# Seven half-block products in the second feed-forward network, with four down lots

**Profiler page.** One profiled execution on the slowest core, in us unless ns is written; L12 is line 12 of the kernel. 1 busy time (PEld: TensorE's weight loads), 2 busy tenths in 40 slices (PEclk: granted clock), 3 DMA queues, 4 the chain that ended last, 5 costly groups with the idle time before them and its releaser, 6 DMA issues.

```text
span 2406.9 us, 43404 instructions
## 1 busy us (share of the span) xinstructions
PE 2354.3 (98%) x18393; PEld 2232.4 (93%) x18393; DVE 1571.9 (65%) x2156; ACT 916.8 (38%) x1297; POOL 460.9 (19%) x566
## 2 busy tenths in 40 slices
PE   8999999999999999999999999999999999999999
PEld 7999999999899999999999999988555699999998
DVE  7956955577655444458956957832788876666654
ACT  5533534443433222235524533234444433222222
POOL 0201200123001102001201230001211113444442
PEclk9999999999999999999999999999999999999999
DMA  4333334332125534333333352322444556988974
GB/s 133 105 109 90 100 90 137 90 84 78 49 63 153 154 109 143 108 97 106 105 98 88 112 100 75 96 71 59 158 158 158 171 162 228 294 294 297 297 243 160
DMA packets 445918, 326.20 MB, mean 136 GB/s; under 512 B 15994, under 2 KB 393126, under 8 KB 445582
## 3 DMA queue, kind: packets, MB, share of 16 engines
q1 hardware_dynamic: 425624, 273.33, 38.7%
q0 software_dynamic: 13232, 42.10, 4.9%
q10 hardware_dynamic: 6896, 8.44, 1.0%
HBM read 278.95 MB, written 44.99 MB: 135 GB/s over the span
## 4 chain that ended last, share of the span: by engine, by line
PE 84%; DVE 8%; DMA 3%; ACT 2%; issue 2%; POOL 0%; SPq 0%; DVEq 0%; ACTq 0%; POOLq 0%
PE ps L2603 56%; PE ps L2696 16%; PE ps L3234 3%; DMA m_c_ring<-in_state_mlstm_C 2%; PE ps L3026 2%; DVE m_qcs L2366 1%; PE ps L2839 1%; PE ps L3160 1%; PE ps L2898 1%; DVE m_acc L2366 1%; DVE m_rstd L1577 1%; DMA m_w_raw<-in_ffn_w_gate 1%; PE ps L3206 1%; PE ps L3147 0%; DVE m_tmp L2379 0%
## 5 line engine op out<-in xcount | busy, mean ns | idle before, releaser
L2603 PE MATMUL ps<-m_n_hi,m_w_hi 128*128 128x260 f32 x2432 | 494.5, 285 | 6.0 <-DVE m_w_lo L1562 5.3
L2603 PE MATMUL ps<-m_n_hi,m_w_lo 128*128 128x260 f32 x2432 | 491.1, 284 | 0.0
L2603 PE MATMUL ps<-m_n_lo,m_w_hi 128*128 128x260 f32 x2432 | 490.2, 283 | 0.0
L1562 DVE TENSOR_TENSOR m_w_lo<-m_w_raw,m_w_hi 128x1024 fp32r<-128x1024 f32 (+1 forms) x226 | 304.8, 1349 | 254.8 <-ACT m_w_hi L837 159.0
L2603 PEld LDWEIGHTS ps<-m_n_hi,m_w_hi 128*128 128x128 f32 x2432 | 376.5, 189 | 9.3 <-issue 5.9
L2603 PEld LDWEIGHTS ps<-m_n_hi,m_w_lo 128*128 128x128 f32 x2432 | 375.9, 189 | 0.0
L2603 PEld LDWEIGHTS ps<-m_n_lo,m_w_hi 128*128 128x128 f32 x2432 | 375.2, 189 | 0.0
L837 ACT ACTIVATE m_w_hi<-m_w_raw 128x1024 fp32r<-128x1024 f32 (+1 forms) x194 | 214.1, 1104 | 189.3 <-PE ps L2603 178.5
L2603 PE MATMUL ps<-m_fh_hi,m_w_lo 128*128 128x260 f32 x1056 | 212.7, 283 | 0.0
L2603 PE MATMUL ps<-m_fh_hi,m_w_hi 128*128 128x260 f32 x1056 | 212.6, 283 | 0.0
L2603 PE MATMUL ps<-m_fh_lo,m_w_hi 128*128 128x260 f32 x1056 | 212.2, 282 | 0.0
(11 more groups left out here) (514 smaller groups left out, 4608.0 us busy)
## 6 DMA issues: line engine op xcount, KB each, us to landing
m_w_raw<-in_ffn_w_down SPq DMA_DIRECT2D x64, 704.0 KB, 4.6
m_c_ring<-in_state_mlstm_C SPq DMA_DIRECT2D x128, 256.0 KB, 3.6
m_u_ring<-in_state_mlstm_C SPq DMA_DIRECT2D x128, 256.0 KB, 5.8
out_C_s<-m_u_ring POOLq DMA_DIRECT2D x128, 256.0 KB, 5.4
m_w_raw<-in_ffn_w_gate SPq DMA_DIRECT2D x47, 512.0 KB, 4.9
m_w_raw<-in_ffn_w_up SPq DMA_DIRECT2D x47, 512.0 KB, 4.9
m_w_raw<-in_ev_w_in SPq DMA_DIRECT2D x32, 512.0 KB, 4.0
m_w_raw<-in_ml_w_in SPq DMA_DIRECT2D x32, 512.0 KB, 4.0
```

The costliest lines, as they stand in the source:

```text
L1562: v.tensor_tensor(w_lo[:, j % 2, 0:kt * P], w_raw[:, j % 2, 0:kt * P], w_hi[:, j % 2, 0:kt * P].bitcast(F32), ALU.subtract).then_inc(S("w_ ...
L2603: last = mm(out[:, t, :], w[:, j % 2, c], r[:, k0 + k, t * HT:(t + 1) * HT], start=start and k == 0 and n == 0, stop=stop and k == kt - 1 ...
```

**Starting point.**

- time, median of 3 runs: 2408.9 us (2404.7 to 2409.19)
- profiled execution: its own time, its span: 2408.7 us, 2406.9 us
- TensorE matmul busy: 2354.3 us, 98%
- VectorE busy: 1571.9 us, 65%
- ScalarE busy: 916.8 us, 38%
- GpSimd busy: 460.9 us, 19%
- chain that ended last: TensorE 84%, VectorE 8%, DMA 3%

**Task.**

```python
D_MODEL, D_FF = 1024, 2816
def swiglu(x, wg, wu, wd):
    return (jax.nn.silu(x @ wg) * (x @ wu)) @ wd
for layer in range(DEPTH):
    x = x + 0.5 * swiglu(rmsnorm(x, ng[0]), ...)
    ...
    y, sr, sh = even_mixer(...)        # layer 0; odd_mixer in layer 1
    x = x + y
    x = x + 0.5 * swiglu(rmsnorm(x, ng[2]), ...)
# sample states of the even mixer: S_new = decay * S + k v^T, one 128x128 matrix
# for each of 8 samples, 4 heads and 2 kinds (retention, HGRN2)
```

**Modification.** FFN 1 takes the form of FFN 2: one plain tile (two products), then 21 blocks of seven half-block products. Its hidden tiles come in four lots that end at 5, 10, 15 and 22, each followed by eight down steps of 5, 5, 5 and 7 tiles; FFNs 0 and 2 keep 11 and 11. It has buffers of its own for token sums, weight sums, split weights, hidden tiles and raw weights (`sm_*`, `m_lot`, `fm_*`, `raw_m`). Its token operands are made at the eight steps of the mixer's output projection ahead of it. In its last lot VectorE makes the low part of FFN 2's operand tile k at down step k+1 rather than k. The 16 state updates move from the gate and up products to down steps of the first three lots, over three slots rather than four.

```diff
-STG = (0, 2)
-NPS = (3, 1)
+NPS = (3, 1, 1)
+LOTS = ((0, 11, 22), (0, 5, 10, 15, 22), (0, 11, 22))
...
+        E_IN_DOWN = ((0, 1, 3, 4, 6), (0, 1, 3, 4, 6), (0, 1, 3, 4, 5, 6))
+        E_DOWN = {w: m for m, w in enumerate((c, d) for c in range(3) for d in E_IN_DOWN[c])}
+        ER = 3
...
# SyncE's queue
+            def even_load(m):
+                r, b, i = m // NS, m % NS, m % ER
...
+                if m >= ER:
+                    sp.wait_ge(S(f"u_kept{i}"), 16 * (m // ER))
+                sp.dma_start(e_upd[:, i, :]..., a[("state_ret", "state_hgrn")[r]][b, 0]...)
+                sp.dma_start(e_upd[:, ER + i, :], e_scr[r, b:b + 1, :].to_broadcast([P, NH * P]))
...
-                for c in range(2):
+                for c in range(NLOT[q]):
...
+                        if q == 1 and b == FIRST[1][0] + 1:
+                            for m in range(ER):
+                                even_load(m)
...
                     for d in range(KD):
+                        load(DN[q] + KD * c + d, d % 2, wv[:, LOTS[q][c]:LOTS[q][c + 1], ...], lot_tiles(q, c), d < 2)
+                        if c + 1 < NLOT[q] and d == 1:
+                            raw_load(FIRST[q][c + 1], wg, wu)
+                        if q == 1 and (c, d) in E_DOWN and E_DOWN[(c, d)] >= ER:
+                            even_load(E_DOWN[(c, d)])
...
# GpSimd
+            for c in range(NLOT[1]):
+                for b in range(FIRST[1][c] + min(c, 1), LAST[1][c] + 1):
+                    weight_sums(b)
+                    if b == FIRST[1][-1] + 1:
+                        keep_state(2 * NS - 1)
+                for d in range(KD):
+                    if (c, d) in E_DOWN:
+                        even_step(E_DOWN[(c, d)])   # new_value(m), then keep_state(m - 1)
+                if c + 1 < NLOT[1]:
+                    weight_sums(FIRST[1][c + 1])
...
# VectorE, down steps
-                        down_out(c, d, u, X_R[q] + KD * c, xs)
+                        down_out(q, c, d)
+                        if q == 1 and (c, d) in E_DOWN:
+                            new_state(E_DOWN[(c, d)])
+                        if last and q == 1:
+                            if d + 1 == KD:
+                                lo(u + 2, 1, KD)
+                            for k in ([d - 1] if d else []) + ([d] if d + 1 == KD else []):
+                                n_low_s(2, k)
+                                acc_add(xs, k, k % 2)
+                                if k in (2, 4, 6):
+                                    token_low(2, k // 2 - 1)
+                                if k in (1, 3, 5):
+                                    token_sums(2, k // 2)
...
# TensorE
-            ffn_plain()
-            third_tiles()
-            ffn_s(1)
+            for q in (1, 2):
+                third_tiles(q)
+                ffn_s(q)
```

More of the change, by code:

```diff
@@ L190, in hybrid_trunk @@
         late_at = (s_at, cur[0] - 4 * T * 4)
-        bs = [[place(f"bs{q}{i}", [P, 4, HT], at=at) for i, at in enumerate((stage_at, late_at)[q])] for q in range(2)]
-        ts = [[place(f"ts{q}{i}", [P, 4, HT], at=at + 2 * T * 4) for i, at in enumerate((stage_at, late_at)[q])] for q in range(2)]
         assert late_at[1] >= b12_at + NT * T * 4
+        bs, ts = ([], [], []), ([], [], [])
+        for q, places in ((0, stage_at), (2, late_at)):
+            for i, at in enumerate(places):
+                bs[q].append(place(f"bs{q}{i}", [P, 4, HT], at=at))
+                ts[q].append(place(f"ts{q}{i}", [P, 4, HT], at=at + 2 * T * 4))
         early_at = stage_at[0] - 4 * DM * 4
@@ L201, in hybrid_trunk @@
         z = place("z", [P, KD, T], at=n_at)
+        tile_at = h_at + 28 * T * 4
+        sm_hi = place("sm_hi", [P, NT, 7, HT], F32R, at=n_at)
+        sm_lo = place("sm_lo", [P, NT, 7, HT], F32R, at=tile_at)
+        raw_m_at = tile_at + 7 * NT * HT * 4
+        raw_m = place("raw_m", [P, 4 * NT * P], at=raw_m_at)
+        ring_at = raw_m_at + 4 * NT * P * 4
+        e_upd = place("e_upd", [P, 6, DH], at=ring_at)
+        mid_lots = 7
+        fm_at = tile_at - 2 * mid_lots * T * 4
+        fm_hi = place("fm_hi", [P, mid_lots, T], F32R, at=fm_at)
+        fm_lo = place("fm_lo", [P, mid_lots, T], F32R, at=fm_at + mid_lots * T * 4)
+        sum_at = n_at + 7 * NT * HT * 4
+        sm_sum = place("sm_sum", [P, 4 * NT * P], at=sum_at)
+        m_lot = []
+        for i in range(2):
+            at = sum_at + 4 * NT * P * 4 + i * 2 * 3 * NT * P * 4
+            m_lot.append((place(f"m_hi{i}", [P, 3 * NT * P], F32R, at=at), place(f"m_lo{i}", [P, 3 * NT * P], F32R, at=at + 3 * NT * P * 4)))
+        assert sum_at + 4 * NT * P * 4 + 4 * 3 * NT * P * 4 <= fm_at
+        for i in range(2):
+            bs[1].append(place(f"bs1{i}", [P, 4, HT], at=h_at + 4 * T * 4 + i * 2 * T * 4))
+            ts[1].append(place(f"ts1{i}", [P, 4, HT], at=h_at + 12 * T * 4 + i * 2 * T * 4))
+        bm_hi = place("bm_hi", [P, NT, HT], F32R, at=h_at + 16 * T * 4)
+        bm_lo = place("bm_lo", [P, NT, HT], F32R, at=h_at + 18 * T * 4)
+        S_HI, S_LO = (s_hi, sm_hi, s_hi), (s_lo, sm_lo, s_lo)
+        B12_HI, B12_LO = (b12_hi, bm_hi, b12_hi), (b12_lo, bm_lo, b12_lo)
+        F_HI, F_LO = (fh_hi, fm_hi, fh_hi), (fh_lo, fm_lo, fh_lo)
+        SUM, A_OF = (s_sum, sm_sum, s_sum), (a_lot, m_lot, a_lot)
+        RAW = [(w_raw[:, :, :].rearrange("p a b -> p (a b)")[:, 0:4 * NT * P], r[:, :]) for r in (raw_b, raw_m, raw_b)]
         cur[0] = h_at
@@ L436, in multiplied @@
             return reach("c_qk", 3 * (n // 4) + n % 4) if n % 4 else reach("c_fa", n // 4 + 1)
[L438 to L445, removed]
+        E_IN_DOWN = ((0, 1, 3, 4, 6), (0, 1, 3, 4, 6), (0, 1, 3, 4, 5, 6))
+        E_DOWN = {w: m for m, w in enumerate((c, d) for c in range(3) for d in E_IN_DOWN[c])}
+        ER = 3
+        assert len(E_DOWN) == 2 * NS
+        e_uses = [len(range(i, 2 * NS, ER)) for i in range(ER)]
+        slot_base = lambda i: (64 + 16 * e_uses[i] if i < ER else 64) if i < 4 else 16 * e_uses[i - 4] if i - 4 < ER else 0
+        kept_base = lambda i: 16 * e_uses[i] if i < ER else 0
         X_STAGE = {"dn0": 1, "out_e": 2, "dn1": 3, "dn2": 4, "out_o": 5, "dn3": 6}
@@ L662, in weight_sums @@
             def weight_sums(b):
-                n = NT * P
-                a21, a22, a11 = (raw_of[raw_set(b)][:, i * n:(i + 1) * n] for i in range(3))
-                s2, s1 = (s_sum[:, i * n:(i + 1) * n] for i in range(2))
+                n, q = NT * P, BLOCKS[b][0]
+                a21, a22, a11 = (raw_of(b)[raw_set(b)][:, i * n:(i + 1) * n] for i in range(3))
+                s2, s1 = (SUM[q][:, i * n:(i + 1) * n] for i in range(2))
                 if b:
@@ L857, in n_high_s @@
                 act.wait_ge(S("x_add"), KD * NORM_S[q] + k + 1)
-                if q and k == 0:
+                if q == 2 and k == 0:
                     act.wait_ge(S("e_new"), 2 * NS)
-                    for i in range(4):
-                        act.wait_ge(S(f"u_kept{i}"), 64)
+                    for i in range(ER):
+                        act.wait_ge(S(f"u_kept{i}"), kept_base(i))
                 if k % 2:
-                    nc.scalar.activation(s_hi[:, k // 2, 1:3, :], two(x[:, k, :]), ACT.Copy, scale=g).then_inc(S("xn_hi"), 1)
+                    nc.scalar.activation(S_HI[q][:, k // 2, 1:3, :], two(x[:, k, :]), ACT.Copy, scale=g).then_inc(S("xn_hi"), 1)
                 else:
-                    nc.scalar.activation(s_hi[:, k // 2, 0, :], x[:, k, 0:HT], ACT.Copy, scale=g)
-                    nc.scalar.activation(b12_hi[:, k // 2, :], x[:, k, HT:T], ACT.Copy, scale=g).then_inc(S("xn_hi"), 1)
+                    nc.scalar.activation(S_HI[q][:, k // 2, 0, :], x[:, k, 0:HT], ACT.Copy, scale=g)
+                    nc.scalar.activation(B12_HI[q][:, k // 2, :], x[:, k, HT:T], ACT.Copy, scale=g).then_inc(S("xn_hi"), 1)
             def first_high(u):
@@ L978, in first_tiles, with third_tiles @@
                 h_high(1)
-            def third_tiles():
-                token_high(1, 3)
-                norm_root(NORM_S[1], by_rstd)
-                a_high(FIRST[1][0])
-                b_high(FIRST[1][0])
+            def third_tiles(q):
+                token_high(q, 3)
+                norm_root(NORM_S[q], by_rstd)
+                a_high(FIRST[q][0])
+                b_high(FIRST[q][0])
             def ffn_s(q):
-                for c in range(2):
+                for c in range(NLOT[q]):
                     for b in range(FIRST[q][c], LAST[q][c] + 1):
@@ L1015, in ffn_s @@
                             dn_high(q, c, d + 2)
-                        if c == 0:
+                        if c + 1 < NLOT[q]:
                             if d == 2:
-                                a_high(FIRST[q][1])
+                                a_high(FIRST[q][c + 1])
                             continue
                         if d + 1 == KD:
-                            hi(DN[q] + 2 * KD, 0, KD)
-                        xs = X_STAGE[f"dn{STG[q]}"]
```

(154 more changed lines are left out.)

243 lines of the change are left out of this document (89 added, 154 removed).

**After the run.** The kernel now needs 0.58% more time.

The changed kernel took 2,420.1 us (median of 5, 2,418.5 to 2,426.4), beside 2,408.1 us for the kernel before: a ratio of 1.0058, with a 95% interval of 1.0045 to 1.0071. (Ratios here are estimated from all runs together and need not equal the quotient of two medians.) It is slower by about 12 us, by the medians, where I forecast 18 us faster.

What follows compares the result with a forecast made beforehand. TensorE was taken to set the end: 30.1 - 3.2 - 2.75 - 3 - 2 - 3 = 16 us saved, likeliest about 18 as some costs overlap. Predicted 2,391 us, between 2,380 and 2,405.

Steps and rivals of the forecast that it cites:

- the late operands: At the third FFN's start: operands come a down step later, so that start worsens, put at 3 us by estimate.
- The removed matmuls: In the second FFN's gate and up products: 252 fewer matmuls on TensorE, saving 30.1 us.
- The blocks and their start: In the second FFN: 21 blocks with slower matmuls lose 3.2 us; their start leaves TensorE idle 2.75 us.
- The updates: In the second FFN's down steps: VectorE's update passes, loads and stores through three slots cause 3 us of stalls.
- the strongest way to a slower kernel: In the down steps: 13 update loads hold the in-order queue, stopping TensorE; 33 us come back, 2,424 us; slower 0.08.
- The changes of lot: In the second FFN: two more changes of lot may cost 1 us each, as VectorE is 40.80 of 50 us busy.

**Why the prediction was wrong.**

**The main cause.** The 16 sample state updates, moved into the short down steps, gave back more than half of the 30 us that the half-block products take off TensorE. With the updates left out the kernel took 2,402.4 us, 3.8 us less than the kernel before, where the change as it is takes 12.0 us more; by the stages, the second FFN lasts 369.0 us without them and 388.5 us with them, 19.5 us. Even then the kernel would have fallen short of the 18 us that I forecast; the late operands below took most of the rest. In the kernel before the updates cost nothing that the profile shows, as its plain products left VectorE less than half busy.

**The removed matmuls: right.** I forecast 252 fewer, 30.1 us. The profile counts 18,393 matmuls before and 18,141 after.

**The blocks and their start: right.** I allowed 3.2 us for slower matmuls in the blocks and 2.75 us for their start. Without the updates the 21 blocks took 216.1 us where 1,764 matmuls at 0.1196 us, the pace of a stretch in which TensorE is never idle, are 211.0, a loss of 5.1 us; the plain tile ahead of them lost less than 1 us more.

**The updates: the step that failed.** I allowed 3 us of stalls for them, and they cost 19.5 us. I had the strongest way to a slower kernel in words (13 loads that hold the in-order queue, 33 us) and gave slower a chance of 0.08. It should have been the main case: 2.8 us of VectorE's passes and the split of a weight tile nearly fill a step of 3.6 us, which I had written myself, and the ring needs a load, a GpSimd pass, a VectorE pass and a store in turn. The runs show three layers. The loads that wait for a store held the weight tiles behind them in SyncE's queue: issued two steps later, they brought the three down lots from 31.5, 31.5 and 36.9 us to 29.9 each, 10 us in all, where I had feared 33. Then the next lot's weight sums waited behind the last update in GpSimd's order (a wait of 6.5 us); done earlier, they took that away, but VectorE's passes beside them stretched, and the down lots went back to 31 us. With both changes the kernel took 2,411.2 us, still 9 us above the one without updates. That this rest is the stretching and VectorE's full steps is read from the timeline, not shown by a run.

**The late operands: mis-sized, and half of their cost not in the sum.** I put 3 us on the third FFN's start. It cost 7.0 us: TensorE now waits 4.0 us ahead of that FFN's first matmul, and from there on the FFN grew by 3.0 us, with a granted clock of 0.83 and 0.91 in the two slices from 1,110 us where it had been full. Ahead of that wait, the last down lot of the second FFN took 45.6 us for 40.2 us of matmuls, and these 5.4 us were not in the sum. The cause was a hand-off between two engines: VectorE made the token sums a step late, ScalarE still split them in the old place, ahead of the weight tile that VectorE needed next, and VectorE was idle for 2.0 us in every second step. With ScalarE's part one step later as well, the lot and the wait behind it took 44.0 us rather than 49.6 us, of which the wait was 3.4 us, and the kernel took 2,415.5 us. Making the operands in their own step again did not help: 50.7 us, 2,419.8 us.

**The changes of lot: a little low.** I allowed 1 us for each of two. Without the updates each of the three short down lots still lost 1.4 us, 4.3 us in all.

**Not in the sum at all.** The token operands of the second FFN moved to the mixer's output projection, which grew from 51.9 to 55.3 us. I took a stage that does not change its matmuls as unchanged. The traces show where: from 680 to 690 us TensorE waited 2.2 us for a weight split (1.4 us before), with the granted clock at 0.83 (full before), and did 53 matmuls where there had been 72. No run here isolates it.

Added up: -30.1, +5.1 and under 1 for blocks and plain tile, +4.3 for three changes of lot, 19.5 for the updates, 5.4, 4.0 and 3.0 for the late operands, 3.4 ahead of the FFN, less some 2 us of waits that the kernel before had in this FFN and 2.2 us by which the rest of the span was shorter. That makes about +11 us; the spans differ by 11.4 us.

**What to carry to other kernels.**

When TensorE's work shrinks, ask of each remaining step whether the other engines still fit under it: work that was free beside a plain product of 5.7 us is not free beside a down step of 3.6 us. A load that waits for a store belongs as late in an in-order queue as its use allows (here that gave back 10 us of down steps), and everything that stands behind a wait in a queue inherits it. When one engine's part of a chain is moved by a step, move its partner's part too; and after each repair look for where the wait has gone.

**What the runs showed of the hardware.**

A pass of VectorE that reads two tensors in SBUF stretched when GpSimd was adding two SBUF tensors: the output's second pass took 2.16 us beside a GpSimd pass of 1.30 us, 0.70 us alone. The first pass on the output, with one input in PSUM, took 0.69 us, as it does alone, within a GpSimd add of 1.65 us (at 808.17 us in the changed kernel). The Trainium skill, "SBUF — State Buffer", section "SBUF: two separate sides", says that VectorE with two SBUF inputs and GpSimd share a port pair as "an **exclusive lock**, not a bandwidth split"; the trace agrees, as 0.70 and 1.30 us make 2.00 of the 2.16. Elsewhere the same pass took up to 2.59 us (with the update loads alone moved, at 805.55 us), more than that sum, and no run here shows why.

TensorE's waits were paid twice in part. After a wait of 3.4 us in the third down lot and one of 3.5 us at the start of the next lot the granted clock was below full (0.83, 0.91 and 0.75 of 2.4 GHz in three slices of 10 us from 970 us, means of the levels 1.2 and 2.4 GHz). In the last of these TensorE was busy throughout and did 66 matmuls, where a full slice holds 84: 2.2 us. With the updates left out, or with both the loads and the weight sums moved, that drop was gone; the one at the end of the last lot (0.83 in two slices) stayed in both. The Trainium skill, "TensorE: Matmul & The Clock Gate", section "What's actually happening", says that the chip sets the clock by how busy the engine has recently been; these rows agree.
